# Where the output projection's reciprocal roots are kept, and when its last sum is taken

## The diff under test

The Exp that gives the output projection's reciprocal root writes to one of two SBUF buffers of 128x512 float32 in turn (`ZR`) and no longer into the sum's PSUM bank; the tails read it there. The sum's bank is free after that Exp, the buffer after the 8th tail. The projection's last pending sum and the Ln and Exp of block 3 are put behind the two tiles of f = 0 of the MLP's up-projection. In `mem_first` the order of queries (q), scores (s) and values (v) goes from "qq sqvq sqvq sqvq sv" to "qqsqsvqsvqsvqvqq".

```diff
+ZR = ("ZR0", "ZR1")
...
     def mem_first(s):
 
-        mem_query(s, 0, 0)
-        mem_query(s, 1, 0)
-        rest = [(u, b) for b in range(1, NBLK) for u in range(2)]
-        for head in mem_heads(0):
-            mem_scores(s, *head)
-            for _ in range(2):
-                if rest:
-                    mem_query(s, *rest.pop(0))
-                    if len(rest) % 2:
-                        mem_values(s, *head)
-            if not len(rest) and head[:2] == (1, 1):
-                mem_values(s, *head)
+        queries = iter([(u, b) for b in range(NBLK) for u in range(2)])
+        scores, values = iter(mem_heads(0)), iter(mem_heads(0))
+        for step in "qqsqsvqsvqsvqvqq":
+            if step == "q":
+                mem_query(s, *next(queries))
+            elif step == "s":
+                mem_scores(s, *next(scores))
+            else:
+                mem_values(s, *next(values))
...
                 if oc == 0:
-                    P.take(OS, ("oss", s, l, b), ("tst", (s, l, 1, b, 7)))
+                    P.take(OS, ("oss", s, l, b), ("ors", (s, l, b, "exp")))
+                    P.take(ZR, ("ors", s, l, b), ("tst", (s, l, 1, b, 7)))
...
-        P.add("oss", s, l)
-        while behind:
+        while len(behind) > 1:
             after_out(behind)
...
                 P.weight(W3, ("up", l, f), (s, half), ("up", (s, l, half, f, 1)))
+                if half == 0 and f == 0:
+                    P.add("oss", s, l)
+                    P.add("ors", s, l, 3)
...
+        buf["ZR0"], buf["ZR1"] = smallb[:].bitcast(F32), small[:, 512:1024]
...
-                    act.activation(out=bank, in_=bank, func=AF.Exp, scale=-0.5).then_inc(*M.at("ors", (s, l, b, "exp")))
+                    act.activation(out=spot("ors", s, l, b), in_=bank, func=AF.Exp, scale=-0.5).then_inc(
+                        *M.at("ors", (s, l, b, "exp")))
...
                 if gi == 1:
-                    rs, y = at("oss", s, l, b)[:], hT[:, oc, bsl(b)]
+                    rs, y = at("ors", s, l, b), hT[:, oc, bsl(b)]
```

## The program it belongs to

```
for i in range(2):
    h = rmsnorm(x, g_pre_mix[i])
    proj = h @ w_in[i]                      # q | k | v | gate or forget logits | memory query
    self_out = retention(...)  if i == 0 else  forgetting_attention(...)
    mem_out = memory_attention(mq, mem, ...)     # 4 heads of 64 over 256 memory tokens
    mixed = concatenate([self_out, mem_out])     # (tokens, 1024)
    x = x + rmsnorm(mixed @ w_out[i], g_post_mix[i])
    h = rmsnorm(x, g_pre_mlp[i])
    u = relu(h @ w_up[i])
    x = x + rmsnorm((u * u) @ w_down[i], g_post_mlp[i])

rmsnorm(x, g) = x * rsqrt(mean(x * x, axis=-1) + 1e-6) * g
```

## The kernel as it stood

| | before |
|---|---|
| time, median of 3 runs | 3768.17 us (3765.19 to 3769.29) |
| the profiled execution's own time | 3772.98 us |
| its span (slowest core; all cores) | 3771.4 us (3745.6 to 3771.4) |
| TensorE (PE) busy | 3424.1 us, 91% |
| scalar engine (ACT) busy | 1747.6 us, 46% |
| vector engine (DVE) busy | 1478.2 us, 39% |
| GpSimd (POOL) busy | 820.4 us, 22% |
| TensorE's share of the chain that ended last | 77% |
| waits of L961 (sum of squares) for the square, L1424 | 11.7 us, 6 times, longest 2.5 |
| waits of L961 for the tail, L1501 | 8.6 us, 4 times, longest 3.3 |
| waits of L1010 (memory values) for the memory's Exp, L1341 | 19.1 us, 18 times, longest 2.6 |

### Profiler output for the unedited kernel

The page is one execution under the profiler, slowest core; times in us unless marked ns, Lnnn a source line. Parts: engine busy times, 40 slices in busy tenths (PEclk is TensorE's granted clock), DMA queues, the critical chain, the costliest instruction groups (busy, mean ns, idle before and its releaser), DMA issues.

```text
span 3771.4 us, 60111 instructions; the slowest of 8 cores (3745.6 to 3771.4 us)
## 1 busy us (share of the span) xinstructions
PE 3424.1 (91%) x19120; PEld 1652.8 (44%) x19120; DVE 1478.2 (39%) x2481; ACT 1747.6 (46%) x3212; POOL 820.4 (22%) x1077
## 2 busy tenths in 40 slices
PE   2898899999899999999949988999999998999996
PEld 1454344444444434444415543444444444444442
DVE  3665542432533345232146645314243332541412
ACT  2676632232788853222126765313237888431310
POOL 1364221212100022121125623212120000221211
PEclk9899999999999999999969999999999999999998
DMA  7344055554100204566464421555531001054654
GB/s 191 63 87 79 9 78 71 76 93 70 16 10 13 35 1 65 73 114 118 70 159 80 94 54 24 78 70 76 73 54 16 13 13 32 11 77 72 120 75 86
DMA packets 138797, 246.22 MB, mean 65 GB/s; under 512 B 19520, under 2 KB 21696, under 8 KB 138496
## 3 DMA queue, kind: packets, MB, share of 16 engines
q0 software_dynamic: 94176, 171.48, 32.0%
q1 hardware_dynamic: 44320, 70.89, 6.7%
HBM read 368.17 MB, written 19.92 MB: 103 GB/s over the span
## 4 chain that ended last, share of the span: by engine, by line
PE 77%; ACT 5%; DVE 5%; issue 5%; DMA 5%; SPq 2%; POOL 1%; DVEq 0%; ACTq 0%; POOLq 0%
PE pb L1177 23%; PE pb L1167 23%; PE pb L943 9%; PE pb L1154 5%; PE pb L1112 4%; PE pb L1129 4%; DMA mixT_s<-scrF 2%; PE pb L1102 2%; PE pb L1027 1%; ACT scrB L1305 1%; DMA wr_s<-wall 1%; PE pb L970 1%; ACT rl_s L1276 1%; DVE hT_s L1489 1%; DMA outT<-scrF 1%
## 5 line engine op out<-in xcount | busy, mean ns | idle before, releaser
L1167 PE MATMUL pb<-hT_s,wr_s 128*128 128x512 bf16 x4096 | 890.7, 380 | 7.8 <-DMA wr_s<-wall 7.6
L1707 POOL DMA_DIRECT2D wr_s<-wall x570 | 305.7, 536 | 1993.8 <-PE pb L1177 759.4
L1167 PEld LDWEIGHTS pb<-hT_s,wr_s 128*128 128x128 bf16 x4096 | 400.8, 98 | 495.0 <-issue 17.0
L1437 ACT ACTIVATE scrB<-pb 128x512 bf16<-128x512 f32 x512 | 304.8, 597 | 571.0 <-PE pb L1167 546.5
L1305 ACT ACTIVATE scrB<-pb 128x512 bf16<-128x512 f32 (+3 forms) x1024 | 485.8, 545 | 118.3 <-PE pb L1132 46.9
L1177 PE MATMUL pb<-mixT_s,wr_s 128*128 128x512 bf16 x2048 | 461.6, 379 | 1.7 <-DMA wr_s<-wall 1.7
L1177 PE MATMUL pb<-u2hi_s,wr_s 128*128 128x512 bf16 x2048 | 454.9, 379 | 0.7 <-DMA wr_s<-wall 0.7
L1443 ACT ACTIVATE scrB<-pb 128x512 bf16<-128x512 f32 x128 | 76.4, 597 | 778.3 <-DVE hT_s L1692 778.3
L1154 PE MATMUL pb<-scrB,u2hi_s 128*128 128x512 bf16 x960 | 335.2, 352 | 53.4 <-ACT scrB L1305 40.6
L1692 DVE CAST hT_s<-pb 128x512 bf16<-128x512 f32 x128 | 82.5, 686 | 728.2 <-PE pb L1177 728.2
L1177 PEld LDWEIGHTS pb<-mixT_s,wr_s 128*128 128x128 bf16 x2048 | 200.3, 98 | 243.8 <-issue 2.7
(11 more groups left out here) (189 smaller groups left out, 4087.6 us busy)
## 6 DMA issues: line engine op xcount, KB each, us to landing
wr_s<-wall POOLq DMA_DIRECT2D x570, 256.0 KB, 4.1
mixT_s<-scrF SPq DMA_DIRECT2D x192, 128.0 KB, 2.3
outT<-scrF SPq DMA_DIRECT2D x64, 256.0 KB, 4.0
u2hi_s<-wall POOLq DMA_DIRECT2D x62, 256.0 KB, 6.2
xT_s<-xT SPq DMA_DIRECT2D x4, 2048.0 KB, 24.0
xT_s<-xT SPq DMA_DIRECT2D x32, 256.0 KB, 5.6
mixT_s<-wall POOLq DMA_DIRECT2D x22, 256.0 KB, 8.6
u2hi_s<-rtab SPq DMA_DIRECT2D x32, 128.0 KB, 4.6
```

The lines of the kernel that those rows point to most:

```text
L1167: ins = pe.matmul(pb[:], lhsT=wu[:, k, :], rhs=hT[:, k, bsl(b)], start=k == 0, stop=k == 7)
L1437: act.activation(out=r[:], in_=at("up", *k)[:], func=AF.Relu).then_inc(*M.at("relu", tuple(k)))
L1707: pool.dma_start(out=buf[slot], in_=wall_d[wall_idx[unit]]).then_inc(*M.at(f"w_{slot}", n, 16))
```

## A guess before measuring

The prediction took TensorE, busy 91% of the span, to bound the kernel. Gains of 5.4 (last sum) and 2.4 (bank) less 1.0 us (memory) made 6.8 us, so 3761 us, 3754 to 3768 in 8 of 10 cases.

## Timing with the edit

New time over old: 1.0061, so slower.

The changed kernel took 3793.68 us (median of 6 runs, 3783.88 to 3797.77) against 3768.73 us for the kernel before, run beside it. The ratio is 1.0061 (95% interval 1.005 to 1.0073): 23 us slower, 0.0061 x 3768.7, where 3761 us had been forecast. Ratios here, and those of the experiments, leave out executions in which some of the cores ran at a lower granted clock throughout.

The account below looks back on a forecast made before the run.

Parts of the forecast that it names:

- the bank, with the tails at their old pace: Block 3's first-tile sum: its 3.32 us wait for block 1's last tail goes; 1.2 us gained, twice, 2.4 us.
- The new wait at the norm's sums: After the freed bank, TensorE waits for squares starting at 3266.88; norm's sums end near 3268.4, where they ended at 3270.25.
- the last sum: Output projection's end: moved behind two up-projection tiles, it keeps 1.35 us of each 2.51 us wait, 5.4 us in all.
- The memory's order: Memory attention: a 0.79 us wait goes, but values outpace their bank's 3.1 us chain; 0.5 us lost, twice.
- The way to the other side: Slower, chance 0.06: values' chain grows to about 5 us, costing 2.5 us at six gaps, clock falls; 3778 us.

## Looking back

### Why the prediction was wrong

**The main cause.** Since the reciprocal root lies in SBUF, each tail of the output projection (a scalar_tensor_tensor of the vector engine) has both its tensors in SBUF, and it and GpSimd's add to x, which reads SBUF too, can hardly run at the same time any more. The kernel before with only the root's place changed, everything else as it was, was slower by 0.60% (ratio 1.0060, 1.0039 to 1.0081), as much as the whole change (1.0061, 1.005 to 1.0073). The times of the parts agree with that of the whole: 1.0068 with the roots in SBUF and the bank freed, and 0.9985 for the two other parts together, make 1.0053. Those tails went from 742 ns to 960 to 975 ns on average, and the adds from 1266 to 1449 ns; the 74 of the 128 tails that met no add stayed at 743 to 752 ns, and the others took up to 1754. Eight adds of a block took 12.84 us where they took 9.84; the casts of the projection's tiles stand behind the tails in the vector engine's order, and TensorE waits for what follows from them. With the root's place alone changed, the four stretches with the output projection were 4.7 to 7.6 us longer, 26.5 us in all.

The Trainium skill, page "SBUF — State Buffer", section "Who interferes with whom", says that a vector instruction with two SBUF inputs contends with a GpSimd instruction that reads SBUF, and that one with at most one SBUF input, outside its two-port modes, does not. The trace agrees on both: the 63 tails with the root in PSUM that ran beside such adds took at most 748 ns, casts from PSUM took 0.68 us beside them in either kernel, and tails with the root in SBUF took up to 1754 ns.

**The step that failed: the bank, with the tails at their old pace.** The prediction took 2.4 us of gain from freeing the sum's PSUM bank early, and reckoned it with tails, casts and squares as they were: the squares start behind a cast "that the same tails hold back", at the same time as before. It saw that the tails set that time, and then left them unchanged although the change moves one of their operands. Its sum has no term for the place from which the tail reads. That term measured about +26 us: 1.0068 (1.0042 to 1.0095) with the roots in SBUF and the bank freed. The freed bank by itself was worth nothing that could be measured: that ratio was 1.0060 (1.0039 to 1.0081) with the roots in SBUF and the bank held to the last tail. A gain of 2.4 us is smaller than these intervals, so the times do not rule it out; but the 19.7 us that TensorE waited for the bank gave way to 13.5 us at the norm's sums and 5.0 us more at the projection's sums. The new wait at the norm's sums that the prediction named did come, and the clock did fall after it; at 3.48 us it was longer than the roughly 2.6 us that the old pace would have given (an estimate from the rows before: TensorE there near 3264.8, the first square near 3267.4).

The trace of the kernel before held the sign. The MLP's tails share the line, and some of them read their root in SBUF. The instructions of line L1501 there, with the shortest, median and longest duration in ns:

```profile
L1501 DVE SCALAR_TENSOR_TENSOR scrF<-hT_s,cst_s,pb x224: 729/742/749, 399.1 to 3765.3; 128x512 f32<-128x512 bf16 x112
L1501 DVE SCALAR_TENSOR_TENSOR mixT_s<-hT_s,cst_s,smallb_s x16: 740/747/1751, 921.3 to 2800.6; 128x512 f32<-128x512 bf16 x16
```

With the root in PSUM none of 224 took more than 749 ns; of these 16 with it in SBUF one took 1751, and it is the only one of them that ran beside an add. The median does not show it, since the 15 others took 740 to 754 ns.

**The step that held: the last sum.** The prediction said that of the 2.51 us for which TensorE stood at each last sum 1.35 would be kept, 5.4 us in all, because the up-projection's second tile then waits for the scalings. That wait came, and counted from the starts of the matmuls 1.08 us were kept at each place, 4.3 in all; the term had one sum behind the two tiles, and there are two. Alone, this part made the kernel faster by 0.30% (ratio 0.997, 0.9959 to 0.9982; 7 to 15 us), and for the rest the prediction had no term. A part of the rest lies in the clock. In the kernel before it fell after the 2.51 us wait at 6 of 32 places (eight cores, four projections), for 1.7 us each, and with the wait gone at none: 1.3 us per core. After the 3.3 us wait for the bank in layer 1, which the kernel with the last sum moved keeps, the eight matmuls behind it ran slower than 1.89 us on 15 of 16 occasions before (eight cores, two sequences) and on 7 of 16 with the last sum moved; an occasion is worth 0.7 to 1.7 us (2.55 to 3.62 - 1.89), which makes 1.1 us per core. Together that comes to 6.7 us, beside 7.6 us by the trace (from the projection's first tile to the down-projection's first matmul, four times) and 11 (7 to 15) by the times; the rest of the 11 was not traced. Why the clock fell less often after the 3.3 us wait was not tested.

**The memory's order: the right sign, half the size.** The prediction counted 0.5 us lost per sequence, since values follow each other faster than their bank comes free. Their stretch, from the first scores to the output projection's first tile, went from 16.3 us to 17.3 or 17.4 on all eight cores of the changed kernel, and to 17.3 on cores 4 to 7 of the kernel with only the last sum and the memory's order changed: 1.0 us per sequence, 2 in all. By the times it is not settled: with the last sum and the new order the ratio was 0.9985 (0.997 to 1.0001) against 0.997 (0.9959 to 0.9982) with the last sum alone.

**The way to the other side.** The prediction gave slower a chance of 0.06 and saw it only in the memory's values waiting some 2.5 us at each of six gaps, with the clock falling there. The changed kernel's values waited 3.4 us in all for their freed bank, 4 times, 1.1 us at the longest. The kernel ended on the slower side by another way, which the prediction had not priced.

### What to carry to other kernels

Before an operand of a vector instruction moves from PSUM to SBUF, count its SBUF tensors, and look at what GpSimd does at the same time: with two, beside adds of GpSimd that read SBUF, the two engines' instructions took turns here, and the price (about +26 us) fell on what stands behind them in order. Look at the longest duration of a line, not only its mean, since a collision shows in a few instances first. Read what a wait costs from the starts of the instructions around it: the idle times of three waits added up to 0.87 us where about 1.2 us were lost (2.51 - 1.08 kept - 0.22 for the second sum). Of a change with several parts, time them apart: here one part was worth 11 us of gain and was hidden under another's 23 us of loss.

### What the runs showed of the hardware

- A tail and an add that shut each other out hand over at a steady pace. In the changed kernel a tail begun during an add ended 0.55 us after it (39 cases, 0.546 to 0.553), though a tail alone takes 0.75, and an add begun during a tail ended 1.12 to 1.13 us after it (44 cases), though one alone takes 1.26. So some 0.2 us of a tail and 0.14 us of an add still ran beside the other, and a pair cost 1.7 us (3284.92 to 3286.60), where the adds before kept a pace of about 1.2 us (9.84 / 8).
- Waits of equal length did not always bring the granted clock down. In the kernel with the last sum alone, eight matmuls took 3.36 us after a wait of 3.31 us on core 2 (granted clock 0.53 of full) and 1.89 us after one of 3.28 us on core 7 (1.00), at the same place.
